# Query's root-mean-square factor per token, applied as the scale of the attention's exponential

## The edit

The squares of the query (`sq`) become the stationary operand, in four blocks of 128 tokens, and two columns of the constant matrix the moving one, so that the mean comes out with tokens on partitions: two columns for each block, one per half. `fin` for a query then works on 128x8 elements and writes `qs`. The multiplication of the query by its factor in `rope` is left out; the exponential takes the factor as its per-partition scale, and the row maximum is multiplied by it first. The row maximum's three instructions are chained by a semaphore.

```diff
@@ -167,7 +167,8 @@
         lamc = sb("lamc", [P, 8])
         dag = sb("dag", [P, 1])
         cw = sb("cw", [P, 2, 8])
-        sb("front", [P, 72])
+        qs = sb("qs", [P, 2, TT, 2])
+        sb("front", [P, 56])
         x = sb("x", [P, KT, S])
         hH = sb("hH", [P, KT, S], F32R)
         hL = sb("hL", [P, KT, S], F32R)
@@ -528,6 +529,13 @@
 
                         pe.wait_ge(*squared.at(l, JOB[job] + 1))
                         bank6(("stat", job))
+                        if job[0] == "dq":
+                            halves = C[:, C_MEAN_H:C_MEAN_H + P].rearrange("p (c d) -> p c d", c=2)[:, :, 0]
+                            for i in range(TT):
+                                m = pe.matmul(bank[6][:, 2 * i:2 * i + 2], sq[:, JOB[job] % 2, i * P:(i + 1) * P], halves,
+                                              start=True, stop=True)
+                            m.then_inc(bank6_full.sem, 1)
+                            return
                         pe.matmul(bank[6][:], cst_at(C_MEAN_H if job[0] in ("dk", "dq") else C_MEAN_D), sq[:, JOB[job] % 2, :],
                                   start=True, stop=True).then_inc(bank6_full.sem, 1)
 
@@ -784,11 +792,12 @@
 
 
                         j = JOB[job]
-                        r = rstd[:, j % 2, :]
+                        query = job[0] == "dq"
+                        r = qs[:, job[1] % 2, :, :].rearrange("p i c -> p (i c)") if query else rstd[:, j % 2, :]
                         act.wait_ge(*bank6_full.at(l, BANK6[("stat", job)] + 1))
                         if j >= 2:
                             act.wait_ge(*scaled.at(l, j - 1))
-                        act.activation(r, bank[6][:], ACT.Ln, bias=eps, scale=1.0 if job[0] in ("dk", "dq") else float(D // P))\
+                        act.activation(r, bank[6][:, 0:2 * TT] if query else bank[6][:], ACT.Ln, bias=eps, scale=1.0 if job[0] in ("dk", "dq") else float(D // P))\
                            .then_inc(bank6_free.sem, 1)
                         act.wait_ge(*bank6_free.at(l, BANK6[("stat", job)] + 1))
                         act.activation(r, r, ACT.Exp, scale=-0.5, bias=cst_at(C_LN8, 1) if job[0] == "dq" else 0.0)\
@@ -874,12 +883,16 @@
                             .then_inc(bank6_free.sem, 1)
 
                     def exponentials(a):
+                        hd, qt = divmod(a, TT)
+                        if qt == 0:
+                            act.wait_ge(*rstd_ready.at(l, JOB[("dq", hd)] + 1))
                         act.wait_ge(*neg_max.at(l, a + 1))
                         if a:
                             act.wait_ge(*w_ready.at(l, a))
                         for c in range(2):
                             e = act.activation(E[:, c, :], bank[4 + c][:], ACT.Exp,
-                                               bias=sm[:, a, c:c + 1], accum_out=sm[:, a, 2 + c:3 + c])
+                                               bias=sm[:, a, c:c + 1], scale=qs[:, hd % 2, qt, c:c + 1],
+                                               accum_out=sm[:, a, 2 + c:3 + c])
                         e.then_inc(exps.sem, 1)
 
                     def head_out(hd):
@@ -1123,6 +1136,9 @@
                         dve.wait_ge(*swapped[n % 2].at(l, 64 * (n // 2 + 1)))
                         ch(dve.scalar_tensor_tensor(other, other, R[:, gain_s:gain_s + 1], sinT[:], ALU.mult, ALU.mult))
                         dve.wait_ge(*squared.at(l, j + 1))
+                        if kind == "dq":
+                            dve.tensor_tensor(q, t, other, ALU.add).then_inc(scaled.sem, 1)
+                            return
                         ch(dve.tensor_tensor(q, t, other, ALU.add))
                         dve.wait_ge(*rstd_ready.at(l, j + 1))
                         dve.tensor_tensor(q, q, rstd[:, j % 2, :], ALU.mult).then_inc(scaled.sem, 1)
@@ -1225,8 +1241,10 @@
                     def row_max(a):
                         dve.wait_ge(*sc_mm.at(l, a + 1))
                         for c in range(2):
-                            m = dve.tensor_reduce(sm[:, a, c:c + 1], bank[4 + c][:], axis=AX.X, op=ALU.max, negate=True)
-                        m.then_inc(neg_max.sem, 1)
+                            ch(dve.tensor_reduce(sm[:, a, c:c + 1], bank[4 + c][:], axis=AX.X, op=ALU.max, negate=True))
+                        hd, qt = divmod(a, TT)
+                        dve.wait_ge(*rstd_ready.at(l, JOB[("dq", hd)] + 1))
+                        dve.tensor_tensor(sm[:, a, 0:2], sm[:, a, 0:2], qs[:, hd % 2, qt, :], ALU.mult).then_inc(neg_max.sem, 1)
 
                     def combine(a):
 
```

## The program it belongs to

```python
q = rms_norm(q.reshape(b, s, DA_HEADS, 2, DA_HEAD_DIM), q_g)   # y = x * rsqrt(mean(x*x) + EPS) * g
k = rms_norm(k.reshape(b, s, DA_HEADS, 2, DA_HEAD_DIM), k_g)
q = apply_rope(q.transpose(0, 2, 3, 1, 4), cos, sin) * (DA_HEAD_DIM ** -0.5)
k = apply_rope(k.transpose(0, 2, 3, 1, 4), cos, sin)
...
scores = einsum('bhcqd,bhckd->bhcqk', qi, k)
probs = softmax(scores, axis=-1)
weights = probs[:, :, 0] - lam * probs[:, :, 1]
return einsum('bhqk,bhkv->bhqv', weights, v)
```

## The kernel as it stood

| what | value |
|---|---|
| time, median of 3 runs | 1449.87 us (1449.49 to 1450.58) |
| profiled execution: its time | 1450.03 us |
| profiled execution: its span | 1448.4 us |
| PE busy | 1411.6 us (97%) |
| PEld busy | 1117.9 us (77%) |
| DVE busy | 836.1 us (58%) |
| POOL busy | 737.6 us (51%) |
| ACT busy | 624.2 us (43%) |
| mean granted clock of PE | 0.998 |

### Profiler output for the unedited kernel

The page is one execution under the profiler, slowest core; times in us unless marked ns, Lnnn a source line. Parts: engine busy times, 40 slices in busy tenths (PEclk is TensorE's granted clock), DMA queues, the critical chain, the costliest instruction groups (busy, mean ns, idle before and its releaser), DMA issues.

```text
span 1448.4 us, 18687 instructions
## 1 busy us (share of the span) xinstructions
PE 1411.6 (97%) x6444; PEld 1117.9 (77%) x6444; DVE 836.1 (58%) x1050; ACT 624.2 (43%) x895; POOL 737.6 (51%) x583
## 2 busy tenths in 40 slices
PE   6989999999999999999999999999999999999999
PEld 4877777777788888878878877776777888888887
DVE  5586598554677667700267857973547776675001
ACT  6333455474444444422343435554744444443111
POOL 3587275427444444343577863752473444443433
PEclk9999999999999999999999999999999999999999
DMA  4212112112232222223222221121122322233222
GB/s 158 80 59 88 59 59 69 52 44 84 88 102 96 92 89 100 101 90 101 87 87 73 86 71 52 55 74 44 59 87 88 98 94 98 87 101 102 87 99 103
DMA packets 36820, 121.05 MB, mean 84 GB/s; under 512 B 4896, under 2 KB 5408, under 8 KB 36768
## 3 DMA queue, kind: packets, MB, share of 16 engines
q1 hardware_dynamic: 36336, 119.63, 25.0%
q10 hardware_dynamic: 432, 0.73, 0.1%
HBM read 114.05 MB, written 2.10 MB: 80 GB/s over the span
## 4 chain that ended last, share of the span: by engine, by line
PE 80%; DVE 6%; POOL 5%; issue 5%; ACT 3%; DMA 0%; POOLq 0%; ACTq 0%; DVEq 0%
PE bank L491 23%; PE bank L493 22%; PE bank L492 22%; PE bank L575 3%; POOL wL L427 2%; PE bank L596 2%; PE bank L543 2%; PE bank L614 2%; PE bank L531 2%; POOL rstd L358 1%; DVE QQ L1213 1%; DVE hL L346 1%; POOL wL L433 1%; PE bank L584 1%; PE bank L605 1%
## 5 line engine op out<-in xcount | busy, mean ns | idle before, releaser
L433 POOL TENSOR_TENSOR wL<-raw,wH 128x1024 fp32r<-128x1024 f32 x134 | 322.7, 2408 | 416.0 <-ACT wH L765 361.7
L491 PE MATMUL bank<-hH,wH 128*128 128x512 f32 x1216 | 487.3, 401 | 22.7 <-DVE hL L346 13.3
L493 PE MATMUL bank<-hL,wH 128*128 128x512 f32 x1216 | 475.7, 391 | 0.0
L492 PE MATMUL bank<-hH,wL 128*128 128x512 f32 x1216 | 475.0, 391 | 0.0
L427 POOL TENSOR_TENSOR wL<-raw,wH 128x256 fp32r<-128x256 f32 x312 | 287.7, 952 | 188.9 <-ACT wH L757 188.9
L491 PEld LDWEIGHTS bank<-hH,wH 128*128 128x128 f32 x1216 | 229.1, 188 | 93.9 <-issue 44.9
L493 PEld LDWEIGHTS bank<-hL,wH 128*128 128x128 f32 x1216 | 228.9, 188 | 49.4
L492 PEld LDWEIGHTS bank<-hH,wL 128*128 128x128 f32 x1216 | 229.4, 189 | 44.7 <-issue 0.5
L765 ACT ACTIVATE wH<-raw 128x1024 fp32r<-128x1024 f32 x116 | 122.5, 1056 | 187.5 <-PE bank L493 184.4
L757 ACT ACTIVATE wH<-raw 128x1024 fp32r<-128x1024 f32 x95 | 100.4, 1057 | 159.2 <-PE bank L493 157.4
L491 PE MATMUL bank<-gH,wH 128*128 (+1 forms) x352 | 139.0, 395 | 0.0
(11 more groups left out here) (155 smaller groups left out, 1715.5 us busy)
## 6 DMA issues: line engine op xcount, KB each, us to landing
raw<-wts SPq DMA_DIRECT2D x211, 512.0 KB, 3.2
x<-xT SPq DMA_DIRECT2D x8, 256.0 KB, 6.0
swp<-K SPq DMA_DIRECT2D x32, 64.0 KB, 2.0
swp<-QO SPq DMA_DIRECT2D x32, 64.0 KB, 2.4
outT<-x SPq DMA_DIRECT2D x8, 256.0 KB, 2.0
raw<-wts ACTq DMA_DIRECT2D x1, 512.0 KB, 4.8
W<-pos SPq DMA_DIRECT2D x1, 256.0 KB, 7.2
R<-par SPq DMA_DIRECT2D x2, 109.0 KB, 3.6
```

Source lines behind the costliest of these rows:

```text
L433: pool.tensor_tensor(wL[:, s, :], raw[:, s, :], wH[:, s, :].bitcast(F32), ALU.subtract)\
L491: pe.matmul(out, wH[:, s, a:a + P], rhs_h, start=first, stop=False)
L492: pe.matmul(out, wL[:, s, a:a + P], rhs_h, start=False, stop=False)
L493: return pe.matmul(out, wH[:, s, a:a + P], rhs_l, start=False, stop=last)
```

## Forecast, written ahead of the run

PE, busy for 97% of the span, was taken to bound the kernel where the change acts. Its 0.5 us and ACT's 0.7 us summed to +1.2 us, giving 1451.1 us, range 1448.0 to 1455.5 us.

## Measured

About level: a run takes 0.18% more time than it did.

| | before | changed |
|---|---|---|
| time, median of 20 runs | 1450.55 us (1449.40 to 1452.18) | 1453.41 us (1450.63 to 1455.18) |
| profiled execution: its time | 1450.03 us | 1453.71 us |
| profiled execution: its span | 1448.4 us | 1452.1 us |
| its mean granted clock of PE | 0.998 | 0.996 |

The ratio of the changed kernel to the one before is 1.0018, with a 95% interval of 1.0011 to 1.0024: 2.9 us slower by the medians, and inside the 0.2% that was called no difference.

A forecast was written before the change was run, and what follows sets the result against it.

The forecast's parts named there:

- PE's own time, and ScalarE's before the last transposes: Attention stretch: PE's only idle time charged to the transposes is 0.6 us, ended by ACT; only these two times count.
- The statistic: PE, each query job: eight weight loads 0.11 us apart replace two; 0.92 us against 0.86 us, 0.5 us over eight jobs.
- The strongest way to be clearly slower: Stationary squares not loaded ahead: 0.66 us more per job, 5.3 us in all, 1455.9 us; slower by over 0.2% had chance 0.22.
- The exponential's scale: ACT, four exponentials before the wait ending each layer's slots: 90 ns each, 0.36 us a layer, 0.7 us in all.
- DVE's chained product and the shorter factors on ACT: DVE's small product and two chained waits per step, ACT's factors shrunk to 128x8: off the path, no effect on time.
- The sum: Whole kernel: PE's 0.5 us for the statistic and ACT's 0.7 us for the exponentials, together +1.2 us.

## Afterwards

### Why the prediction was right about the paths and short in the sum

The main cause lies on ScalarE, in two places that make about 1.5 of the measured 2.9 us by the traces; in the profiled pair nearly all of the rest is TensorE's clock, which the change may or may not have moved. First, the new waits for the query's factor, one per head, lengthened every round of the ConvGLU loop of the first layer by 0.1 us, about 0.8 us in all. With the waits alone added to the kernel before, a round grew from 22.08 to 22.15 us and the time by 0.9 us (± 0.4) at equal clock; with the waits alone taken out of the changed kernel, a round fell from 22.17 to 22.09 us and the time by 1.65 us (± 0.5). Second, each exponential takes 89 ns more with its scale from a tile, and PE's wait for ScalarE at the end of the slots grew from 1.1 to 1.8 us over the two layers; with a constant scale it was 1.1 us again, and the time 1.3 us (± 0.5) less.

- **PE's own time, and ScalarE's before the last transposes, were to set the end in the attention stretch.** Right. PE's idle time in that stretch (180 to 440 us) grew only where ScalarE ends it, from 0.6 to 0.9 us in the first layer.
- **The statistic was to cost 0.06 us per query job, 0.5 us in all.** Near for one job, too large in the sum. The weight loads come 0.11 us apart, as was put down, and the load behind the last of them is no longer hidden: the statistic and the value matmuls behind it take 0.04 us more. But most of this is made up behind the job. Start by start against the changed kernel with one 128x512 statistic put back, all eight jobs cost 0.1 us. In time, that statistic gave 0.6 us (± 0.5) in the changed kernel and nothing (-0.1 ± 0.6) with the constant scale. The strongest way to be clearly slower, squares that aren't loaded ahead and 0.19 us for each load, did not happen.
- **The exponential's scale was to cost 90 ns each, 0.36 us a layer, 0.7 us in all.** Right: 89 ns each, and 0.7 us more of PE's waits. The Trainium skill, "ScalarE: Activation LUTs", section "What ACT_TABLE_LOAD costs", puts one more per-partition operand of an ACTIVATE at about 93 ns; the traces agree, with 686 ns for bias alone and 775 ns with both.
- **DVE's chained product and the shorter factors on ACT were to change nothing.** Near. With the scale and the statistic put back, these and ScalarE's waits remain, and the kernel takes 0.1 us (± 0.6) more than the one before with the waits alone. Start by start, every kernel with these parts gains 0.17 us just behind the first query job of each layer, at 133 and 847 us, 0.3 us in all, which the sum had at nothing. Which of the two parts gives it wasn't tried.
- **The sum ended at +1.2 us.** This is the step that failed. It counted no term for ScalarE's new waits, which are long fulfilled when ScalarE reaches them and cost nothing where they stand. They act later, in the loop that starts at 395 us: in each round one weight copy starts 0.17 to 0.18 us after its semaphore instruction and not 0.09 us after it. That copy lies in the ring ScalarE, GpSimd, PE, which paces the loop.
- **What the sum left to chance** is the clock. In the profiled run of the changed kernel the array was at 1.2 GHz for 6.8 us at 83 us and for 3.4 us at 1110 us; in that of the kernel before, for 3.4 us at 85 us only, as long as PE had work. Over all runs the mean granted clock was 0.9968 after and 0.9979 before, and 0.76 us per 0.001 makes that 0.8 us. At an equal clock the change costs 2.3 us (± 0.4). The first of these stretches lies before anything that the change touches. Whether the change makes the later ones more frequent is open: the kernels were not all timed in one series, and without ScalarE's waits the changed kernel's clock was 0.9978.

The two profiled runs can be added up. Their matmuls end up 3.7 us apart: 2.3 us fall in the two stretches of lower clock (1.0 us at 83 us, 1.3 us at 1110 us), 0.8 us in the loop, 0.7 us at the waits for ScalarE and 0.1 us at the statistics, 0.1 us comes before 82 us, and 0.3 us is gained. So without the clock this pair puts the change at about 1.3 us. That this is so near the forecast +1.2 us is luck: the statistic was put 0.4 us too high, the gain of 0.3 us was missed, and the waits' 0.8 us was not there. Between these 1.3 us and the 2.3 us at equal clock 1.0 us is not settled. The straight line allows 0.9 us for a low stretch that costs 1.0 to 1.5 us in the traces, so part of it is likely still the clock, but each kernel has one trace only.

### What to carry to other kernels

Before a wait is added "for safety", ask whether another wait on the same path implies it. Such a wait can cost nothing where it stands and still slow a loop far behind it, if an engine of that loop is in the ring that paces it; so compare the length of a round of every loop, those too that the change doesn't touch. Taking a factor as a per-partition scale saves a pass on VectorE and is paid on ScalarE, so look first at which of the two ends the last wait. When a sum comes out near what the traces add up to, compare it term by term before it is trusted: here terms were wrong in both directions.

### What the runs showed of the hardware

- One more semaphore instruction in ScalarE's program, 250 us ahead of a loop, delayed one fixed instruction of each round of this loop by 0.08 to 0.09 us, in one of two layers. 24 more in PE's program ahead of the same loop did nothing (step 0.41 us at most). The Trainium skill, "Runtime: NRT & Kernel Launch", section "Instruction fetch mechanics", says that engines read their program in blocks of 256 instructions and that the cost of crossing a block is mostly hidden. A crossing that isn't hidden would fit one fixed instruction per round, but no run here shows where the blocks lie, and it wasn't tried to move the loop by other amounts.
- Four small statistic matmuls of two columns (eight passes) take nearly as long as one of 512 (0.79 against 0.86 us): the passes start 0.11 us apart, as the loads of their stationary operands do, and only the first load is hidden.
- In a kernel whose PE is busy for 97% of the span, the mean granted clock moved between 0.995 and 0.999 from run to run of the kernels here, at some 0.76 us per 0.001. One stretch of 3.4 us at 1.2 GHz, not 2.4, put the work behind it 1.0 to 1.5 us later. A difference of 1 us needs the clock beside the time.
